# A hybrid decoder layer: x loaded first, the norm from token rows, five projections per channel quarter, modulation weights every three qkv slots

**Trace summary.** One profiled execution on the slowest core, in us unless ns is written; L12 is line 12 of the kernel. 1 busy time (PEld: TensorE's weight loads), 2 busy tenths in 40 slices (PEclk: granted clock), 3 DMA queues, 4 the chain that ended last, 5 costly groups with the idle time before them and its releaser, 6 DMA issues.

```text
span 1906.9 us, 33257 instructions
## 1 busy us (share of the span) xinstructions
PE 1829.6 (96%) x13916; PEld 1701.2 (89%) x13916; DVE 895.5 (47%) x1054; ACT 725.2 (38%) x856; POOL 52.7 (3%) x109
## 2 busy tenths in 40 slices
PE   6889999998889999999998999999999999999997
PEld 3669989896549999998986999999999999999997
DVE  2547343234764434444348444444444445565565
ACT  2423323334664343334446333333333334454453
POOL 0001000004310000000000000000000000000000
PEclk9999999999999999999999999999999999999999
DMA  9998868854455454547874664444445445444541
GB/s 319 338 366 283 293 233 289 289 209 162 154 180 175 155 174 155 169 161 247 304 265 153 232 234 154 165 165 159 170 155 173 155 154 177 156 154 156 175 156 50
DMA packets 189565, 382.21 MB, mean 200 GB/s; under 512 B 8774, under 2 KB 9246, under 8 KB 189184
## 3 DMA queue, kind: packets, MB, share of 16 engines
q1 hardware_dynamic: 185408, 375.68, 56.7%
q10 hardware_dynamic: 2760, 2.72, 0.5%
q0 software_dynamic: 1312, 2.58, 0.4%
HBM read 376.15 MB, written 4.81 MB: 200 GB/s over the span
## 4 chain that ended last, share of the span: by engine, by line
PE 91%; DVE 3%; ACT 2%; DMA 2%; issue 1%; ACTq 0%; DVEq 0%
PE bank L531 28%; PE bank L533 27%; PE bank L532 27%; PE bank L541 4%; DMA ada<-in_w_ada 1%; PE bank L829 1%; DMA bf<-in_b_f 1%; PE bank L763 1%; PE bank L549 1%; PE bank L746 0%; DVE w_lo L1348 0%; PE bank L777 0%; PE bank L584 0%; PE bank L781 0%; PE bank L592 0%
## 5 line engine op out<-in xcount | busy, mean ns | idle before, releaser
L531 PE MATMUL bank<-a_lo,w_hi 128*128 128x288 f32 x3648 | 1088.2, 298 | 19.0 <-DVE a_lo L1476 5.4
L532 PE MATMUL bank<-a_hi,w_hi 128*128 128x288 f32 x3648 | 1080.2, 296 | 0.0
L533 PE MATMUL bank<-a_hi,w_lo 128*128 128x288 f32 x3648 | 1076.7, 295 | 0.0
L1348 DVE TENSOR_TENSOR w_lo<-raw,w_hi 128x2048 fp32r<-128x2048 f32 x244 | 559.2, 2292 | 781.9 <-ACT w_hi L949 781.5
L949 ACT CAST w_hi<-raw 128x2048 fp32r<-128x2048 f32 x244 | 465.4, 1908 | 847.3 <-PE bank L533 845.9
L531 PEld LDWEIGHTS bank<-a_lo,w_hi 128*128 128x128 f32 x3648 | 687.9, 189 | 38.1 <-issue 23.7
L533 PEld LDWEIGHTS bank<-a_hi,w_lo 128*128 128x128 f32 x3648 | 691.0, 189 | 0.0
L532 PEld LDWEIGHTS bank<-a_hi,w_hi 128*128 128x128 f32 x3648 | 689.2, 189 | 0.0
L541 PE MATMUL bank<-ada,cT 128*32 128x512 f32 x544 | 66.7, 623 | 6.4 <-DMA ada<-in_w_ada 5.0
L1461 DVE TENSOR_TENSOR a_lo<-hid,a_hi 128x1152 fp32r<-128x1152 f32 x44 | 59.4, 1352 | 14.7 <-ACT a_hi L981 14.7
L541 PEld LDWEIGHTS bank<-ada,cT 128*32 128x32 f32 x544 | 15.9, 112 | 41.5 <-issue 32.8
(11 more groups left out here) (293 smaller groups left out, 1027.0 us busy)
## 6 DMA issues: line engine op xcount, KB each, us to landing
raw<-in_w_ffn_in SPq DMA_DIRECT2D x88, 1024.0 KB, 4.9
raw<-in_w_in SPq DMA_DIRECT2D x80, 1024.0 KB, 5.1
ada<-in_w_ada SPq DMA_DIRECT2D x68, 1024.0 KB, 9.3
raw<-in_w_ffn_out SPq DMA_DIRECT2D x44, 1024.0 KB, 5.1
ada_o<-in_w_ada SPq DMA_DIRECT2D x26, 1024.0 KB, 9.0
raw<-in_w_o SPq DMA_DIRECT2D x16, 1024.0 KB, 5.2
raw<-in_cache_k SPq DMA_DIRECT2D x16, 512.0 KB, 4.5
raw<-in_cache_v SPq DMA_DIRECT2D x16, 512.0 KB, 4.5
```

The costliest lines, as they stand in the source:

```text
L531: pe.matmul(acc, w_hi[buf][:, a, cols], lo[:, kt, :], start=first and a == 0, stop=False)
L532: pe.matmul(acc, w_hi[buf][:, a, cols], hi[:, kt, :], start=False, stop=False)
L533: mm = pe.matmul(acc, w_lo[buf][:, a, cols], hi[:, kt, :], start=False, stop=last and a == SK - 1)
L1348: tt(w_lo[buf][:, :, :], raw[s][:, :, :], w_hi[buf][:, :, :].bitcast(F32), ALU.subtract).then_inc(raw_turn, 1)
```

**Starting point.**

- median of 3 runs: 1907.48 us (1906.52 to 1908.8)
- the profiled execution's own time: 1908.52 us
- its span: 1906.9 us
- TensorE matmul busy: 1829.6 us, 96%
- VectorE busy: 895.5 us, 47%
- ScalarE busy: 725.2 us, 38%
- read from HBM: 376.15 MB, 200 GB/s over the span

**Computes.**

```python
m = jax.nn.silu(c) @ w_ada + b_ada                 # (9, 6 * 2048)
sh1, sc1, gt1, sh2, sc2, gt2 = jnp.split(m[:, None, :], 6, axis=-1)
h = _rmsnorm(x, g_pre) * (1.0 + scale) + shift     # rms over the 2048 channels
q, k, v, f, u, bg, cg, ga, gb = _split_cols(h @ w_in, IN_SIZES)
...                                                # attention of q, k, v, f
y_conv = _conv_causal(cg * u, w_conv, T)           # three taps, 1024 channels
b = (bg * y_conv) @ w_ob
...                                                # merge, w_o, norm, feed-forward
```

**Modification.**

- `x_rows` is loaded ahead of all weights, on SyncE's queue, and not on ScalarE's.
- The sums of squares of the norm come from the token rows (three ScalarE squares with a sum over the 2048 channels) and not from the transposed x with 32 matmuls with ones; the root is computed on three columns, laid on a diagonal and spread by three matmuls.
- In a quarter the scale group comes first, then the shift group. `prepare_scale` makes x * rstd * A once the scale is known; the shift is added for the prompt tokens in ScalarE's cast to `a_hi` and in VectorE's `a_lo`.
- Five projections (both halves of u and C, the first half of B) are summed over the quarters, where it were three; only the second half of B is left behind them, with one modulation group. There are 20 + 4 slots, where it were 12 + 12. The convolution of the first half moves among the last rounds.
- In q, k, v a modulation group comes every three slots, and not every four (8 groups and not 6).
- The forget weights `wf` are loaded during the rounds and not at the start.

```diff
+    CUT = 5
+    ROUNDS = CUT * (KT // SK)
+    N_B1 = N_UCB + ROUNDS
     G_UCB = 0
-    G_UCB1 = G_UCB + PER_HALF
-    G_QKV = G_UCB1 + 3
+    G_B1 = G_UCB + ROUNDS
+    G_QKV = G_B1 + 1
...
+    ADA_EVERY = 3
...
-                col = (g % 2) * D + (g // 2) * SN
+                col = (1 - g % 2) * D + (g // 2) * SN
...
+            for b in range(2):
+                sp.dma_start(x_rows[:, b, :], x_prompt[0, b * P:b * P + P, :]).then_inc(s_x, 16)
+            sp.dma_start(x_rows[0:TS, 2, :], x_sample.rearrange("s t n -> (s t) n")).then_inc(s_x, 16)
             load_first(0)
+            load_rounds(0, 1)
             load_first(1)
+            load_rounds(1, 3)
+            load_first(2)
+            load_rounds(3, 6)
+            load_first(3)
+            load_rounds(6, 9)
+            load_first(4)
+            load_rounds(9, 11)
+            load_first(5)
+            load_rounds(11, 13)
+            load_first(6)
+            load_rounds(13, 15)
+            load_first(7)
+            load_rounds(15, ROUNDS)
+            for t in range(SK):
+                load_w(N_B1 + t, t % RAW, wv_in[t, :, :, CB + SN:CB + 2 * SN])
+                if t == 2:
+                    for q in range(SK):
+                        load_ada(SK * A_B1 + q, q, wv_ada[q, :, :, A_B1 * SN:A_B1 * SN + SN])
...
-                    if t % 4 == 2:
-                        ga = a0 + ADA_PER_HALF * i + t // 4
+                    if t % ADA_EVERY == 2:
+                        ga = a0 + ADA_PER_HALF * i + t // ADA_EVERY
...
-            def sum_squares(c, n, sq):
-
-                pe.wait_ge(sq_done, n + 1)
-                for a in range(SK):
-                    mm = pe.matmul(bank[7][:, 0:NT], ones[:, 0:P], sq[:, a, :], start=c == 0 and a == 0,
-                                   stop=c == 3 and a == SK - 1)
-                mm.then_inc(ms_ps, 1)
...
             for kt in range(KT // 2):
                 turn_x(kt)
+            pe.wait_ge(cT_ready, 1)
+            pe.wait_ge(ada_copied, 1)
+            ada_slot(0, 1)
+            ada_slot(1, 1)
             for kt in range(KT // 2, KT // 2 + 4):
                 turn_x(kt)
+            ada_slot(2, 1)
             for kt in range(KT // 2 + 4, KT):
                 turn_x(kt)
+            ada_slot(3, 1)
+            pe.wait_ge(vec_ready, 1)
+            ada_transpose(0)
+            pe.wait_ge(m4_done, 1)
+            pe.wait_ge(diag_done, 1)
+            for b in range(3):
+                rows = min(P, NT - b * P)
+                mm = pe.matmul(bank[7][:, b * P:b * P + rows], ones[0:rows, 0:P], diag[0:rows, b, 0:rows],
+                               start=True, stop=True)
+            mm.then_inc(diag_ps, 1)
+            ada_group(1)
             ada_transpose(1)
+            round_product(0)
+            round_product(1)
+            ada_group(2)
+            round_product(2)
+            ada_transpose(2)
+            round_product(3)
+            ada_group(3)
+            round_product(4, 3)
+            for c in (1, 2):
+                round_product(CUT * c)
                 ada_group(2 * c + 2)
+                round_product(CUT * c + 1)
                 ada_transpose(2 * c + 2)
+                round_product(CUT * c + 2)
                 ada_group(2 * c + 3)
+                round_product(CUT * c + 3)
+                ada_transpose(2 * c + 3)
+                round_product(CUT * c + 4)
...
             def split_h(c):
+                k0 = SK * c
                 act.wait_ge(x_upd, c + 1)
-                split_act(xn[c % 2], 0, a_hi, SK * c)
+                for a in range(SK):
+                    nc.scalar.activation(a_hi[:, k0 + a, 0:TP], xn[c % 2][:, a, 0:TP], ACT.Identity,
+                                         bias=mods[:, k0 + a, 0:1])
+                nc.scalar.copy(a_hi[:, k0:k0 + SK, TP:NT], xn[c % 2][:, :, TP:NT]).then_inc(act_hi, 1)
 
             def first_root():
 
-                nc.scalar.preload_act_table_set("natural_log_exp_and_others")
+                act.wait_ge(s_x, 48)
+                act.wait_ge(sumsq_done, 1)
+                for b in range(3):
+                    rows = min(P, NT - b * P)
+                    nc.scalar.activation(squares[0:rows, :], x_rows[0:rows, b, :], ACT.Square,
+                                         accum_out=small[0:rows, 12 + b:13 + b]).then_inc(sumsq_done, 1)
+                    act.wait_ge(sumsq_done, 2 + b)
...
+                dve.wait_ge(sumsq_done, 4)
+                ts(small[:, 0:3], small[:, 12:15], 1.0 / D, EPS, ALU.mult, ALU.add).then_inc(ms_done, 1)
                 dve.wait_ge(root_done, 1)
-                own.mark(ts(sq4[:, 1, :], sq4[:, 1, :], -0.5, None, ALU.mult))
-                refine_root(1)
+                own.mark(tt(small[:, 6:9], small[:, 0:3], small[:, 3:6], ALU.mult))
+                own.wait()
+                own.mark(tt(small[:, 6:9], small[:, 6:9], small[:, 3:6], ALU.mult))
+                own.wait()
+                own.mark(ts(small[:, 6:9], small[:, 6:9], -0.5, 1.5, ALU.mult, ALU.add))
+                own.wait()
+                own.mark(tt(small[:, 6:9], small[:, 6:9], small[:, 3:6], ALU.mult))
+                own.wait()
+                for b in range(3):
+                    ins = ts(diag[:, b, :], ident[:, :], small[:, 6 + b:7 + b], None, ALU.mult)
+                ins.then_inc(diag_done, 1)
+
+            def first_rstd():
+                dve.wait_ge(diag_ps, 1)
+                nc.vector.tensor_copy(rstd[:, :], bank[7][:, 0:NT]).then_inc(rstd_ready, 1)
+                dve.wait_ge(rstd_ready, 1)
...
+            def prepare_scale(c):
 
                 k0 = SK * c
-                own.wait()
-                add_bias(k0, k0 + SK)
+                dve.wait_ge(ada_mods, 2 * c + 2)
                 add_bias(KT + k0, KT + k0 + SK)
                 scaled(modA, 0, 1, 1.0, k0, k0 + SK)
-                modulate(xn[c % 2], modA, 0, k0).then_inc(x_upd, 1)
+                for a in range(SK):
+                    own.mark(stt(xn[c % 2][:, a, 0:TP], xT[:, k0 + a, 0:TP], modA[:, k0 + a, 0:1], rstd[:, 0:TP],
+                                 ALU.mult, ALU.mult))
+                v = xn[c % 2][:, :, TP:NT]
+                own.mark(tt(v, xT[:, k0:k0 + SK, TP:NT], rstd[:, TP:NT].unsqueeze(1).broadcast_to([P, SK, TS]),
+                            ALU.mult))
+                own.wait()
+                v = seqs(v, SK)
+                own.mark(tt(v, v, cond(modA, k0, SK), ALU.mult))
+
+            def prepare_shift(c):
+
+                k0 = SK * c
+                dve.wait_ge(ada_mods, 2 * c + 3)
+                add_bias(k0, k0 + SK)
+                v = seqs(xn[c % 2][:, :, TP:NT], SK)
+                tt(v, v, cond(mods, k0, SK), ALU.add).then_inc(x_upd, 1)
+                dve.wait_ge(x_upd, c + 1)
 
             def h_lo(c):
 
+                k0 = SK * c
                 dve.wait_ge(act_hi, c + 1)
-                tt(a_lo[:, SK * c:SK * c + SK, :], xn[c % 2][:, :, :],
-                   a_hi[:, SK * c:SK * c + SK, :].bitcast(F32), ALU.subtract).then_inc(act_lo, 1)
+                for a in range(SK):
+                    stt(a_lo[:, k0 + a, 0:TP], xn[c % 2][:, a, 0:TP], mods[:, k0 + a, 0:1],
+                        a_hi[:, k0 + a, 0:TP].bitcast(F32), ALU.add, ALU.subtract)
+                tt(a_lo[:, k0:k0 + SK, TP:NT], xn[c % 2][:, :, TP:NT], a_hi[:, k0:k0 + SK, TP:NT].bitcast(F32),
+                   ALU.subtract).then_inc(act_lo, 1)
...
+            for kt in range(KT):
+            add_first(0)
+            first_rstd()
+            prepare_scale(0)
+            split_round(0)
+            prepare_shift(0)
+            split_round(2)
+            split_round(3)
+            split_round(4)
+            prepare_scale(1)
+            split_round(5)
+            prepare_shift(1)
+            for c in (1, 2):
+                split_round(CUT * c + 2)
+                later_round(CUT * c + 1)
+                split_round(CUT * c + 3)
+                add_first(2 * c + 2)
+                prepare_scale(c + 1)
+                later_round(CUT * c + 2)
+                split_round(CUT * c + 4)
+                later_round(CUT * c + 3)
+                split_round(CUT * c + 5)
+                add_first(2 * c + 3)
+                prepare_shift(c + 1)
+                h_lo(c + 1)
+                later_round(CUT * c + 4)
+                split_round(CUT * c + 6)
+                later_round(CUT * c + 5)
```

More of the change, by code:

```diff
@@ L134, in layer @@
     ADA_FIRST = 2 * D // SN
[L135 to L138, removed]
+    ADA_EVERY = 3
+    ADA_PER_HALF = PER_HALF // ADA_EVERY
+    A_B1 = ADA_FIRST
+    A_QKV = A_B1 + 1
+    ADA_MAIN = A_QKV + HALVES * ADA_PER_HALF
     O_ADA = 3
@@ L147, in layer @@
     PIECES = KT // PIECE
-    Q_O = 4
+    Q_O = 0
     Q_X1 = Q_O + KT
     Q_F = Q_X1 + PIECES
-    M_O = 4
+    M_O = 0
     M_X1 = M_O + 1
@@ L222, in layer @@
         c_rows = place("c_rows", [NC, D], where=off_split + 3 * D * 4)
-        c_sig = place("c_sig", [NC, D], where=off_act)
```

(231 more changed lines are left out.)

123 lines of the change are left out of this document (29 added, 94 removed).

**Predicted.** TensorE was taken to bound nearly the whole kernel, transfers its start. Fifteen products end at 169 us, not 185.7, a gain of 17; costs of about 1 us each on VectorE and in q, k, v. Forecast 1892 us, 1881 to 1902.

**Outcome.** Run time stayed within half a per cent, down by 0.25%.

| | before | after |
|---|---|---|
| median | 1908.11 us (1906.52 to 1908.8, 12 runs) | 1903.33 us (1901.05 to 1905.64, 12 runs) |
| span of the profiled execution | 1906.9 us | 1901.9 us |

The ratio is 0.9975, with a 95% interval of 0.9966 to 0.9984: 4.8 us less, where some 16 were forecast. The time lies just above the range.

What follows compares the result with a forecast made beforehand.

Steps and rivals of the forecast that it cites:

- The first product starts near 49 us: Start of the kernel: some 12 MB at 341 GB/s, 42 us with late refills, then some 7 us of modulation and splitting.
- q, k, v will hold with a modulation group every three slots: In q, k, v: 7.3 MB in 22.2 us need 330 GB/s, the chip gave 377 at best; cost 0 to 8 us, likely 1.
- The transfers do not bind the rounds: Rounds of the input projection: per quarter 13 MB take 40 us against 39 us of TensorE work, so transfers bound little.
- The group at 54.49 us: Start before the change: last slot of the second group multiplied at 54.49 us, first product at 60.94, set against 49 after.
- I add 2 us for waits: In the rounds: 2 us for waits, as transfers and TensorE work nearly match, taking the end of fifteen products from 167 to 169.
- 1 us for VectorE: Among the last rounds: VectorE, 16.05 us busy of 20, gets six more sums and the convolution; cost 1 us or so.
- The sum stopped at fifteen products: Rounds: fifteen products done at 185.7 us before and 169 after, a gain of 17 us, the same work remaining behind.
- the case of a slower kernel: q, k, v and rounds: transfers fall behind, TensorE waits some 25 us with lower clock after each wait; 1914 us, chance of slower 0.03.
- A product was put at 6.2 us: Rounds: a product is 48 matmuls, 6.2 us from 217 matmuls in 28 us; used before and after the change.

**Why the prediction was wrong.**

**The main cause.** The change brought 4.8 us (1908.11 to 1903.33, ratio 0.9975, 0.9966 to 0.9984), not the 16 forecast, because TensorE's earlier start was given back in the rounds of the input projection. At the turn to the third and to the fourth channel quarter, VectorE's program had the split of the next weight slot ahead of the shift of the next quarter. Each time TensorE stood 2.69 us, and the products behind ran at a granted clock of 0.81 and 0.86, 1.4 and 2.7 us longer. With only the shift put ahead of the split the kernel took 1894.5 us (ratio 0.9917, 0.9901 to 0.9934): 8.8 us less, with both waits gone and a granted clock of 1.00 there. The measured time was 11.3 us above the forecast of 1892; this order alone accounts for 8.8 of them.

**What was right.**

- *The first product starts near 49 us.* It started at 46.96, against 60.94 before, 14.0 us earlier. The way there holds in part. The forecast put 12 MB at 341 GB/s, 42 us with late refills, and 7 us of modulation and splitting; 12.6 MB had moved by 39.67 us (318 GB/s), the last slot of the second group had waited 1.66 us for its transfer, and from its end at 40.73 it took 6.2 us. But the bytes alone do not set this start: with only the loads of x put back on ScalarE's queue the same bytes were loaded, and the first product came at 51.82. That the number was 2 us off and not more is in part luck.
- *q, k, v will hold with a modulation group every three slots.* TensorE was busy 189.83 us of 190 in 250 to 440 us, and the core moved 277 GB/s there; 1 us had been set aside, none was needed.
- *The transfers do not bind the rounds.* No product in the rounds waited for a transfer; the core moved up to 387 GB/s there (80 to 100 us).

**What was wrong.**

- *The group at 54.49 us was taken for the second.* The prediction compared the two starts as if the same work lay behind them. Before, the second group ended at 49.41, and the group at 54.49 was the third, multiplied while the norm was still being made. The kernel after has only two behind it at its first product. One group, 3.6 us of TensorE, has to be taken from the 14.0: 10.4 are left. The rows that should have been read are these, of the kernel before; the last row is the third group's transposes, behind the first product:

```profile
48.35 1.06 PE L541 MATMUL bank<-ada,cT 128*32 128x512 f32 x8
50.40 0.66 PE L549 MATMUL bank<-ident,ada_sb 128*128 128x128 f32 x4 [0.98 <-ACT ada_sb L977]
50.98 2.78 PE L541 MATMUL bank<-ada,cT 128*32 128x512 f32 x24
...
69.19 0.60 PE L549 MATMUL bank<-ident,ada_sb 128*128 128x128 f32 x4
```

- *"I add 2 us for waits" in the rounds, and 1 us for VectorE.* That was the term that failed most. The 2 us were set aside for transfers, and none of the waits was for one. The 1 us came from VectorE's busy share and its added work, but the waits for VectorE from the first product to 247 us were 8.8 us (1.68, 2.69, 2.69, 0.59, 1.19). The share was no guide: in 120 to 140 us, where TensorE stood 2.69 us, VectorE was busy 10.81 us of 20 (in the row below, behind TensorE's 17.30 and its weight loads' 17.10). What counted was the order of its instructions. With two of the five sums cut to 32 of 288 columns the waits stayed at 2.42 and 2.43 us, and the kernel took 1902.44 us.

```profile
120.00:140.00 20.00, 17.30 (x121) 17.10 (x120) 10.81 (x19) 5.61 (x7) 0.00 (x0) 0.91 0.77 283
```

- *The sum stopped at fifteen products, and the rounds go on to twenty.* At the end of the fifteenth the kernel after was at 177.3 us; the kernel before was at 193.9 with a ninth group in it, 190.3 without. So 13.0 us were gained there. The second long wait with its slower products and the waits of 0.59 and 1.19 us, 7.2 us together, came behind that point.
- *No term for the clock in the sum.* Only the case of a slower kernel named a lower clock after waits. Behind each of the two long waits the products ran below full clock, 4.1 us in all. The Trainium skill's page "TensorE: Matmul & The Clock Gate", under "What's actually happening", says that the clock is released by activity and is halved by default; the granted clock of 0.81 and 0.86 right behind the waits, and 1.00 where they are gone, agrees with it.
- *A product was put at 6.2 us.* It is 6.5. The 217 matmuls in 28 us held those of a modulation group, which take 3.64 us for 32, less than a product's. The forecast used it for the last eight of the fifteen products before (2.4 us too little) and for all fifteen after (4.5 too little), so 2.1 us of the gain that it forecast came from this.

**The sum as the traces have it.** The first product is 14.0 us earlier, less 3.6 for the third group: 10.4. Waits from there to 247 us: 8.8 after, against 5.8 before (0.21, 1.65, 0.85, 2.40, 0.71), 3.0 lost. Clock, by how much longer the work took than at clock 1.00: 6.8 after (2.7 in the first two products, then 1.4 and 2.7) and 5.6 before (1.8 in the first product, 3.8 around the waits at 97 to 111 and 130 to 145 us), 1.2 lost. That leaves 6.2 us. At 247 us the kernel after has done two products (13.0) more and two groups (some 8) fewer, so it is 5 ahead; about 1 us is not told apart. The median says 4.8.

**Where the 14 us at the start came from.** Two terms, both at TensorE: the second group is multiplied 8.7 us earlier (it ends at 40.73, not 49.41), and from there to the first product it takes 6.2 and not 11.5 us, 5.3 less, as root, norm and scale are done when the shift comes. Of the first, 4.8 come from the loads of x leaving ScalarE's queue. With x alone put back there the first product starts at 51.82 us and the kernel takes 1908.48 us, no gain at all over the kernel before (ratio 0.9997, 0.9987 to 1.0007). That was not x itself, which was in SBUF by 16.65 us, but the small rows behind it (norm weights, biases, conv state), in at 19.25 and not 14.46. The other 3.9 us were not taken apart by a run; in the kernel before the 32 matmuls with ones stood from 40.40 to 48.35 us right ahead of the second group's last slot, and in the kernel after this slot follows only a wait of 1.66 us for its transfer.

**What stays open.** With the sums also put ahead of the convolution tiles the kernel took 1892.37 us, and its waits there shrank from 1.8 to 0.8 us; its interval overlaps that of the shift alone, so the time does not show that gain. The wait of 1.68 us at 91.99, at the turn to the second quarter, was not tried. The split ahead of the shift is not its cause: VectorE had waited 2.88 us for the transposes of that group, which ended at 87.13, and it is 1.68 us too with the shift put ahead of the split in the later quarters.

**What to carry to other kernels.**

When a change brings an engine's work earlier, count what else it had done by then: two starts are comparable only with the same work behind them. Price a side engine by its program order at each hand-over, not by its busy share: ask which instruction stands ahead of the one that the bottleneck waits for, and whether that one itself waits; filling its wait with the urgent work was worth 8.8 us here and cost nothing. A small load that much depends on should not stand behind a large one in the same queue.

**What the runs showed of the hardware.**

- A wait of 2.69 us on TensorE cost 4.1 us once (2.69 + 1.4, clock 0.81 over the next product) and 5.4 us once (2.69 + 2.7, clock 0.86 over the next three): half as much again, and twice as much. Waits of 0.59 and 1.19 us were followed by products of full speed (the product behind the first took from 202.78 to 209.41). So was the wait of 1.68 us at 91.99. In the kernel before, waits of 0.21 and 1.65 us within 3 us were followed by a clock of 0.86 over the next product (103.80 to 111.19), so the length of one wait does not settle it.
- Small loads of 8 to 64 KB landed 4.8 us later when 2.25 MB of x stood ahead of them in ScalarE's queue and not in SyncE's, with the same bytes moved in all. The Trainium skill, "DMA: Bandwidth & Descriptors", under "Queues, rings and completion order", says that each DMA engine takes descriptors in ring order and turns between the queues' rows; the 14.46 and 19.25 us agree. The same page, under "Issuing engines are not separate DMA queues", says that several issuing engines save only the issue time; for the bytes moved in all that may hold, but what the first product waited for came 4.8 us apart, and here the measurement decides.
